# State transposes behind the merge stage, and branch splits spread over its first step

## What was changed

The state tile takes its place in the plan behind the merge stage's tiles, on TensorE and on ScalarE alike. `fout` leaves the memory that it shared with the merge's buffers and has its own. The merge's first step is written out, and the loop runs over the other three; in the first step each branch's four splits of `o` stand directly in front of its tiles, where before all twelve stood ahead of the stage.

```diff
     s["pair"] = Stage(plan, PAIRS, 4, 24)
+    s["merge"] = Stage(plan, 4, 6, 12)
     s["state"] = Stage(plan, 1, 0, 1)
-    s["merge"] = Stage(plan, 4, 6, 12)
...
+        fout = sb("fout", [P, 4, NO])
...
-                fout = sb("fout", [P, 4, NO], F32, m2)
...
-                st = S["state"]
-                pe.wait_ge(f_ready, L + 1)
-                wait_apart(pe, freed[st.slot(0)], st.turn(0, L))
-                for t in range(4):
-                    last = pe.transpose(ps[st.slot(0)][0:NO, 0, t * P:(t + 1) * P], fout[:, t, :], ident)
-                last.then_inc(filled[st.slot(0)], 1)
...
                         for j in range(2, 4):
                             plain(mg, 4 * b + j, 4 * b + j, range(4 * b, 4 * b + 4), oh, ol, L, i)
+
+                st = S["state"]
+                pe.wait_ge(f_ready, L + 1)
+                wait_apart(pe, freed[st.slot(0)], st.turn(0, L))
+                for t in range(4):
+                    last = pe.transpose(ps[st.slot(0)][0:NO, 0, t * P:(t + 1) * P], fout[:, t, :], ident)
+                last.then_inc(filled[st.slot(0)], 1)
...
-                st = S["state"]
-                wait_tile(st, 0, L)
-
                 act.wait_ge(f_ready, L + 1)
-                for c in range(12):
-                    act.activation(oh[:, c, :], o[:, c, :], ACT.Copy).then_inc(oh_ready, 1)
-                act.activation(frow[:, :], ps[st.slot(0)][0:NO, 0, :], ACT.Copy).then_inc(freed[st.slot(0)], 1)
                 mg = S["merge"]
-                with act.Fori(0, mg.steps) as i:
+
+                def split_merged(b):
+                    for c in range(4 * b, 4 * b + 4):
+                        act.activation(oh[:, c, :], o[:, c, :], ACT.Copy).then_inc(oh_ready, 1)
+
+                def merge_step(i, first):
                     for b in range(3):
+                        if first:
+                            split_merged(b)
                         for j in range(4):
                             k = 4 * b + j
                             split_ahead(mg, k, k, L, i)
...
+                merge_step(0, True)
+                with act.Fori(1, mg.steps) as i:
+                    merge_step(i, False)
+                st = S["state"]
+                wait_tile(st, 0, L)
+                act.activation(frow[:, :], ps[st.slot(0)][0:NO, 0, :], ACT.Copy).then_inc(freed[st.slot(0)], 1)
...
-                for c in range(12):
-                    dve.wait_ge(oh_ready, L * 12 + (c + 1))
-                    dve.tensor_tensor(ol[:, c, :], o[:, c, :], oh[:, c, :].bitcast(F32), ALU.subtract).then_inc(o_ready, 1)
                 mg = S["merge"]
-                with dve.Fori(0, mg.steps) as i:
+
+                def split_merged(b):
+                    for c in range(4 * b, 4 * b + 4):
+                        dve.wait_ge(oh_ready, L * 12 + (c + 1))
+                        dve.tensor_tensor(ol[:, c, :], o[:, c, :], oh[:, c, :].bitcast(F32), ALU.subtract).then_inc(o_ready, 1)
+
+                def merge_step(i, first):
                     for b in range(3):
+                        if first:
+                            split_merged(b)
                         for j in range(4):
...
+                merge_step(0, True)
+                with dve.Fori(1, mg.steps) as i:
+                    merge_step(i, False)
```

## The program it belongs to

```python
def hybrid_layer(x, p, attn_fn, lru_h0, lru_buf, sc_buf):
    x = x + 0.5 * swiglu(rms_norm(x, p['ffn1_norm']), p['ffn1_w_in'], p['ffn1_w_out'])
    h = rms_norm(x, p['mix_norm'])
    q, k, v, f, bx_in, by_in, sb, sc, sx, g = split_columns(h @ p['w_in'])
    ...
    o_a = attn_fn(q, k, v, logf)
    xc, lru_buf_new = causal_dwconv(bx_in, lru_buf, p['lru_conv_w'])
    hb, h_last = rg_lru(xc + p['lru_conv_b'], lru_h0, ...)
    o_b = hb * jax.nn.gelu(by_in)
    uc, sc_buf_new = causal_dwconv(sc * sx, sc_buf, p['sc_conv_w'])
    o_c = sb * uc
    wb = p['w_branch']
    gates = jax.nn.sigmoid(g.reshape(n, t, N_BRANCH, D_MODEL))
    merged = (gates[:, :, 0] * (o_a @ wb[:WIDTH_A])
              + gates[:, :, 1] * (o_b @ wb[WIDTH_A:WIDTH_A + WIDTH_B])
              + gates[:, :, 2] * (o_c @ wb[WIDTH_A + WIDTH_B:]))
    x = x + merged @ p['w_out']
    x = x + 0.5 * swiglu(rms_norm(x, p['ffn2_norm']), p['ffn2_w_in'], p['ffn2_w_out'])
    return x, (k, v, logf, h_last, lru_buf_new, sc_buf_new)
```

## The kernel as it stood

| | |
|---|---|
| time, median of 3 runs | 2927.22 us (2925.56 to 2929.83) |
| the profiled execution's own time | 2922.63 us |
| its span in the profile | 2921.0 us |
| TensorE busy | 2876.8 us, 98% |
| VectorE busy | 1462.1 us, 50% |
| ScalarE busy | 986.9 us, 34% |
| GpSimd busy | 118.5 us, 4% |
| chain that ended last, by engine | TensorE 95%, VectorE 2% |

### Profiler output for the unedited kernel

How to read it: one execution, slowest core, us unless ns; L and a number is a source line. 1 busy time by engine, 2 the same in 40 slices (tenths; PEclk the granted TensorE clock), 3 DMA queues, 4 the chain that set the end, 5 groups by cost and what they waited for, 6 DMA issues and landing times.

```text
span 2921.0 us, 55041 instructions
## 1 busy us (share of the span) xinstructions
PE 2876.8 (98%) x21664; PEld 2815.2 (96%) x21664; DVE 1462.1 (50%) x2025; ACT 986.9 (34%) x1295; POOL 118.5 (4%) x104
## 2 busy tenths in 40 slices
PE   7999999999999999999999999999999999999999
PEld 6999999898899999999999999998889999999998
DVE  4434356677545444343554343576665444444444
ACT  4212123555533332111332211335554333321124
POOL 1000001000000010000100000100000001000001
PEclk9999999999999999999999999999999999999999
DMA  3222223333222222222222222233332222222222
GB/s 119 86 75 84 87 72 99 89 93 89 79 79 86 86 87 76 83 86 74 86 83 78 87 87 86 73 89 89 95 102 67 86 79 94 77 83 87 84 75 90
DMA packets 299022, 248.82 MB, mean 85 GB/s; under 512 B 20643, under 2 KB 296307, under 8 KB 298919
## 3 DMA queue, kind: packets, MB, share of 16 engines
q1 hardware_dynamic: 296775, 242.44, 26.9%
q0 software_dynamic: 2144, 4.98, 0.5%
HBM read 240.04 MB, written 7.34 MB: 85 GB/s over the span
## 4 chain that ended last, share of the span: by engine, by line
PE 95%; DVE 2%; issue 1%; ACT 1%; DVEq 1%; DMA 0%; POOLq 0%; ACTq 0%; SPq 0%
PE ps L464 87%; PE ps L630 1%; PE ps L568 1%; PE ps L569 1%; PE ps L570 1%; PE ps L648 1%; PE ps L610 1%; DVE tmp L1059 1%; PE ps L695 0%; PE ps L617 0%; PE ps L632 0%; DMA xin<-in_x_sample 0%; PE ps L663 0%; ACT whi L795 0%; POOLq L1471 0%
## 5 line engine op out<-in xcount | busy, mean ns | idle before, releaser
L795 ACT ACTIVATE whi<-wraw 128x1024 fp32r<-128x1024 f32 x452 | 471.9, 1045 | 1554.6 <-PE ps L464 1542.7
L464 PE MATMUL ps<-hh,whi 128*128 128x288 f32 x4480 | 965.9, 297 | 11.7 <-DVE wlo L1053 5.3
L464 PE MATMUL ps<-hl,whi 128*128 128x288 f32 x4480 | 959.1, 296 | 0.0
L464 PE MATMUL ps<-hh,wlo 128*128 128x288 f32 x4480 | 959.1, 296 | 0.0
L1053 DVE TENSOR_TENSOR wlo<-wraw,whi 128x1024 fp32r<-128x1024 f32 x452 | 543.9, 1204 | 401.1 <-ACT whi L795 400.3
L464 PEld LDWEIGHTS ps<-hh,whi 128*128 128x128 f32 x4480 | 722.5, 189 | 14.5 <-DVE wlo L1053 6.3
L464 PEld LDWEIGHTS ps<-hl,whi 128*128 128x128 f32 x4480 | 722.7, 189 | 0.0
L464 PEld LDWEIGHTS ps<-hh,wlo 128*128 128x128 f32 x4480 | 722.3, 189 | 0.0
L1087 DVE TENSOR_TENSOR tmp<-tmp,ps 128x576 f32<-128x576 f32 x176 | 132.6, 753 | 505.3 <-PE ps L464 504.3
L464 PE MATMUL ps<-ah,wlo 128*128 128x288 f32 x1408 | 302.2, 296 | 0.0
L464 PE MATMUL ps<-ah,whi 128*128 128x288 f32 x1408 | 302.2, 296 | 0.0
(11 more groups left out here) (296 smaller groups left out, 2425.1 us busy)
## 6 DMA issues: line engine op xcount, KB each, us to landing
wraw<-in_ffn_w_in SPq DMA_DIRECT2D x88, 1024.0 KB
wraw<-in_ffn_w_out SPq DMA_DIRECT2D x32, 1024.0 KB
wraw<-in_w_in SPq DMA_DIRECT2D x28, 1024.0 KB
wraw<-in_w_in SPq DMA_DIRECT2D x56, 512.0 KB
wraw<-in_ffn_w_out SPq DMA_DIRECT2D x16, 768.0 KB
wraw<-in_w_branch SPq DMA_DIRECT2D x24, 512.0 KB
wraw<-in_w_out SPq DMA_DIRECT2D x9, 1024.0 KB
kv<-in_cache_k SPq DMA_DIRECT2D x128, 64.0 KB, 1.9
```

Source lines behind the costliest of these rows:

```text
L464: last = pe.matmul(ps[slot][:, half, 0:HF], weights, rhs[:, k, half * HF:(half + 1) * HF], start=(start and c == 0 and n == 0), stop=(stop ...
L795: act.activation(split_tile(into, j, rowwise), raw_tile(slot, j, rowwise), ACT.Copy).then_inc(hi_ready, 1)
```

## Measured

New time over old: 0.9967, so close to no change.

| | before | after |
|---|---|---|
| median | 2927.02 us (7 runs) | 2917.34 us (7 runs) |
| lowest and highest | 2923.46 to 2929.83 us | 2916.08 to 2917.85 us |
| profiled execution, its span | 2922.63 us, 2921.0 us | 2916.41 us, 2914.7 us |

The ratio is 0.9967 with a 95% interval of 0.9955 to 0.9979, so the change takes 9.7 us off, by the interval 6 to 13 us. The time lies in the predicted range.

The account below looks back on a forecast made before the run. TensorE, busy for 98% of the span, was taken to set the end. Terms 7.8 - 1.4 + 4.0 = 10.4 us, taken as 11 since half of the transposes may hide, gave 2916.3 us, range 2911.5 to 2920.5.

Parts of the forecast that it names:

- TensorE bounds the kernel, and the hole ahead of the first gate tile is on its path: Behind each layer's pair stage: the first gate tile follows at once, 3.9 us earlier per layer, 7.8 us in both.
- The transposes return behind the merge: Behind the merge on TensorE: the moved state transposes cost 0.68 us or less each time, -1.4 us; half may hide.
- The granted clock does not fall without the idle time: Behind the two holes: without idle time no fall from 1.00 to 0.63 and 0.79, gaining 4.0 us.
- The other 0.5 us: In the stretch before each six-microsecond clock window: about 0.5 us more gained, beside 3.5 us for the windows.
- The spread splits cost nothing: Merge's first step, ScalarE: first four splits (2.3 us) fit under two gate tiles, the others under the next; no cost.
- The case against: Second and third branch splits delay weight splits 2.3 us, four times, clock falling some 2 us each: about 2933 us; chance 0.02.

## Review

### Why the prediction was right, and which terms were mis-sized

The main cause is the wait that TensorE no longer makes. Before the change it stood idle for 3.23 us in each layer (the hole, below) behind the pair stage's last matmuls, until VectorE signalled that the new states were gathered, and did the merge's first gate tile, which reads nothing of them, only behind that; and the gate tile then ran at a lower clock. With that wait alone put back into the changed kernel the time was 2926.76 us, against 2926.52 us of the kernel before in the same comparison and 2917.34 us of the changed kernel; with the state transposes put back in front and only the splits spread it was 2927.29 us; with the transposes moved and the splits left together 2918.49 us. The state tile's buffer `fout` kept its own memory in all three runs, so that part of the change is not the cause.

Step by step:

- *TensorE bounds the kernel, and the hole ahead of the first gate tile is on its path.* Right. Forecast was a start 3.9 us earlier per layer, 7.8 us in both. In the traces the gate tile starts 0.47 us after the start of the pair stage's last matmuls where it was 4.56 us, so 4.1 us earlier, in either layer, 8.2 us in both. The forecast counted from the end of those last matmuls, but the gate tile's first matmul starts 0.19 us before that end.
- *The transposes return behind the merge, -1.4 us, or half of that where they hide in a wait.* Mis-sized. There they take 0.35 us rather than 0.68, and the output projection's first tile waits for VectorE's last operand anyway: that wait shrank from 1.11 to 0.63 us, and the way from the last branch matmul to its end is 7.19 us before and 7.08 us after. The term is nil: all of their time hides.
- *The granted clock does not fall without the idle time, 4.0 us.* The mechanism is right, the size too high. TensorE's granted clock was 0.63 and 0.79 in the windows of six microseconds behind the two holes (a mean of its two levels of 2.4 and 1.2 GHz) and is 1.00 after the change. The forecast compared it with the end of an earlier step of the pair stage, where the same matmuls are followed at once by the next tile and the clock is 1.00. With the hole kept but filled with matmuls whose results nothing used, the clock stayed 1.00 and the time was 2923.37 us, 3.4 us below the run with the empty hole. In the traces of before and after the clock accounts for 5.90 + 4.71 - 8.2 + 0.7 = 3.1 us (the gain of the two layers from the pair stage's last matmuls to the first output matmul, less the earlier start, plus the transposes that now lie in between). The forecast multiplied each window by one minus the clock, 3.5 us in all, as if half the clock were half the pace. Pairs of matmuls of the first gate tile before show that it is not:

```profile
761.96 0.68 PE L464 MATMUL ps<-hl,whi 128*128 128x288 f32 x2
762.44 0.68 PE L464 MATMUL ps<-hh,wlo 128*128 128x288 f32 x2
...
767.16 0.42 PE L464 MATMUL ps<-hl,whi 128*128 128x288 f32 x2
767.43 0.43 PE L464 MATMUL ps<-hh,wlo 128*128 128x288 f32 x2
```

  They follow each other every 0.48 us at the low level and every 0.27 us at the high one, so a microsecond at the low level loses 0.44 us and the two windows 3.1 us, by an estimate from these rows. The other 0.5 us, for the stretch before each window, was too much: of the gate tile only 0.67 us lie there, in the first layer, worth some 0.3 us. The transposes lost as much per layer to the low clock there (0.68 us against 0.35 us after), but that time is part of the earlier start already.
- *The spread splits cost nothing.* Right. The first four end on ScalarE at 766.81 us, and the weight split behind them waits 1.13 us more for TensorE. By the traces they even earn a little: without the spreading TensorE waits 0.96 us per layer for the third tile's weights, but the medians of 2918.49 and 2917.34 us do not separate that. The case against, that the later splits delay the weights behind them, did not come: in the merge's first step of the changed kernel TensorE waits for nothing.

The sum that was forecast, 11 us, compares with 9.7 us measured (6 to 13 us by the interval). That it comes so close is in part luck: the transposes were counted too dear and the clock too high, by nearly the same amount. The traces of the changed place alone give 5.90 + 4.71 us up to the output projection and 0.94 us from there to the end of the wait that hides the transposes, 11.6 us; the two profiled executions differ by only 6.2 us, since the one after lost about 5.3 us against the one before in other places, 4.0 us of it ahead of the first layer's merge (the pair stage's last matmuls start at 760.73 us after and 756.77 us before). The work there is the same. Most of what differs is told in the last section.

On the pace at the two clock levels the Trainium skill's page "TensorE: Matmul & The Clock Gate", section "Back-to-back issue gap", gives N/1.2 ns as the gap of a matmul of N columns taken by itself at the low level, 480 ns for a pair of 288 by an estimate from that; the trace agrees, with pairs 0.48 us apart behind the hole (761.96 to 762.44 us). At the high level the same section's N/2.4 + 2.5 ns, likewise without the weight load of each matmul, makes 245 ns a pair by an estimate; the trace has 0.26 to 0.27 us, and the trace decides.

### What to carry to other kernels

On the bounding engine, look for work that waits for another engine's last result while the next tile of that engine needs nothing of it, and let the tile go first; read what the wait costs from its idle time and from the clock behind it, here 3.2 us and another 1 to 3 us in each layer. Put the delayed work where that engine waits anyway, and it is free. When a pile of preparation then stands in front of the first weights, cut it so that each piece comes just ahead of its use: alone that gains nothing, but behind the first change it takes away the wait that would come next.

### What the runs showed of the hardware that was not expected

TensorE has two paces at the same granted clock. Windows of TensorE in the same stretch of the first layer's feed-forward part (length, busy, matmul records, granted clock), of the kernel before and of the run with only the splits spread:

```profile
220.00:260.00 40.00, 40.00 (x303) 1.00 0.29 92
```
```profile
220.00:260.00 40.00, 40.00 (x310) 1.00 0.24 79
```

Both are busy throughout at a clock of 1.00, yet one does 2.3% more: pairs of matmuls follow each other every 0.260 us instead of 0.266 us. In the latter run's profiled execution the fast pace lasted from about 60 to 420 us, which is worth 0.023 x 360 = 8 us, and that one execution took 2918.41 us where the median of its kernel is 2927.29 us. The profiled execution with the filled hole has the fast pace over the same stretch, and took 2913.11 us where its median is 2923.37 us. In the profiled execution before, the fast pace holds from 48 to about 140 us and again from about 1500 to 1580 us; after the change, from about 1000 to 1040 us. What starts and ends it was not found, and that the whole spread between executions of one kernel comes from it is not shown. It is a reason to compare medians of several.

The clock, too, falls in some executions and not in others at the same place. Near the start TensorE waited 2.99 us for VectorE in the profiled execution before, and the clock stayed at 1.00 in the windows of 4 us behind it; after the change it waited 1.82 us there and the clock was 0.71 in the 4 us from 50 us on. By an estimate this fall cost 1.5 us (seven pairs, most at 0.48 us), and the fast pace up to 140 us gained the execution before 0.023 x 92 = 2.1 us: together most of the 4.0 us by which the one after reaches the merge later.
